# Low parts of one weight chunk from GpSimd to VectorE, with the value tiles' order changed on TensorE and ScalarE

**Profiler page.** How to read it: one execution, slowest core, us unless ns; L and a number is a source line. 1 busy time by engine, 2 the same in 40 slices (tenths; PEclk the granted TensorE clock), 3 DMA queues, 4 the chain that set the end, 5 groups by cost and what they waited for, 6 DMA issues and landing times.

```text
span 478.9 us, 9895 instructions; the slowest of 8 cores (463.6 to 478.9 us)
## 1 busy us (share of the span) xinstructions
PE 453.4 (95%) x3633; PEld 325.7 (68%) x3633; DVE 300.7 (63%) x560; ACT 158.3 (33%) x318; POOL 141.7 (30%) x104
## 2 busy tenths in 40 slices
PE   4999999999899969999899999999998999999997
PEld 4777773788778737887678888878855455554553
DVE  1894286779789997888754475556554766740310
ACT  2970253385532343442523122222222333422010
POOL 0000100133676797754732133344230110010000
PEclk9799999999999997999955599999998999999999
DMA  7982104662234243333221504443297979801001
GB/s 136 290 239 66 44 1 111 178 199 84 59 69 143 67 130 112 109 112 108 82 87 41 150 1 133 140 152 127 68 320 188 338 257 283 313 25 48 0 10 37
DMA packets 26543, 60.56 MB, mean 126 GB/s; under 512 B 7288, under 2 KB 7680, under 8 KB 26496
## 3 DMA queue, kind: packets, MB, share of 16 engines
q1 hardware_dynamic: 21888, 43.15, 30.3%
q0 software_dynamic: 4608, 16.78, 11.4%
HBM read 57.78 MB, written 2.14 MB: 125 GB/s over the span
## 4 chain that ended last, share of the span: by engine, by line
PE 69%; DVE 17%; issue 5%; DMA 4%; ACT 3%; POOL 1%; DVEq 0%; SPq 0%; ACTq 0%; POOLq 0%
PE ps L1522 24%; PE ps L1859 9%; PE ps L1515 5%; DVE big L968 4%; PE ps L2055 3%; PE ps L2034 3%; DVE sc L1139 2%; PE ps L1548 2%; DMA big<-in_xT 2%; DVE kwork L1190 2%; PE ps L1939 2%; PE ps L1841 2%; PE ps L1692 2%; DVE ps L1189 2%; PE ps L1677 2%
## 5 line engine op out<-in xcount | busy, mean ns | idle before, releaser
L526 POOL TENSOR_TENSOR sm<-sm,half 128x8 f32<-128x8 f32 (+3 forms) x18 | 23.0, 1280 | 164.5 <-DVE sm L986 68.7
L1522 PE MATMUL ps<-whi,xhi 128*128 128x512 f32 x128 | 59.0, 461 | 3.8 <-POOL wlo L392 3.8
L1522 PE MATMUL ps<-xhi,whi 128*128 128x512 f32 x128 | 53.3, 416 | 4.4 <-DVE xlo L1035 4.4
L1522 PE MATMUL ps<-wlo,xhi 128*128 128x512 f32 x128 | 53.9, 421 | 0.0
L1522 PE MATMUL ps<-whi,xlo 128*128 128x512 f32 x128 | 53.8, 420 | 0.0
L1522 PE MATMUL ps<-xlo,whi 128*128 128x512 f32 x128 | 50.9, 398 | 0.0
L1522 PE MATMUL ps<-xhi,wlo 128*128 128x512 f32 x128 | 50.9, 398 | 0.0
L968 DVE SCALAR_TENSOR_TENSOR big<-vmem,cst,big 128x1024 f32<-128x1024 f32 x24 | 39.0, 1627 | 2.5 <-ACT utail L688 0.6
L1522 PEld LDWEIGHTS ps<-whi,xhi 128*128 128x128 f32 x128 | 26.0, 203 | 15.3 <-issue 10.7
L1522 PEld LDWEIGHTS ps<-xhi,whi 128*128 128x128 f32 x128 | 24.7, 193 | 11.5 <-issue 7.1
L392 POOL TENSOR_TENSOR wlo<-wraw,whi 128x512 fp32r<-128x512 f32 x16 | 29.4, 1871 | 8.3 <-ACT whi L659 8.3
(11 more groups left out here) (385 smaller groups left out, 895.9 us busy)
## 6 DMA issues: line engine op xcount, KB each, us to landing
wraw<-in_w_chunks SPq DMA_DIRECT2D x48, 256.0 KB, 3.3
wmem<-in_w_chunks SPq DMA_DIRECT2D x16, 512.0 KB, 9.0
wraw<-in_w_chunks SPq DMA_DIRECT2D x8, 512.0 KB, 6.8
big<-in_w_out SPq DMA_DIRECT2D x8, 512.0 KB, 6.7
big<-in_xT SPq DMA_DIRECT2D x7, 512.0 KB, 9.4
big<-in_w_up_b SPq DMA_DIRECT2D x4, 512.0 KB, 10.9
xmem<-in_w_up_a SPq DMA_DIRECT2D x4, 512.0 KB, 9.2
big<-in_xT SPq DMA_DIRECT2D x2, 256.0 KB, 9.3
```

The source lines that it names most:

```text
L526: return nc.gpsimd.tensor_tensor(dst, src, n, ALU.pow).then_inc(signalled(signal), 1)
L1522: ins = T.matmul(dst, left[u], right[v], start=first and i == 0, stop=last and i == 2, **more)
```

**Starting point.**

| what | value |
|---|---|
| time, median of 3 runs | 479.36 us (478.13 to 479.54) |
| the profiled execution: its own time | 480.58 us |
| its span on core 3, the slowest | 478.9 us |
| span of the fastest core | 463.6 us |
| mean granted TensorE clock, core 3 and fastest core | 0.947 and 0.993 |
| TensorE matmul busy in the span | 453.4 us (95%) |
| VectorE busy | 300.7 us (63%) |
| GpSimd busy | 141.7 us (30%) |
| a low part on GpSimd (128x512), x16 | mean 1871 ns |
| a low part on VectorE (128x512), x6 in 100 to 240 us | mean 861 ns |
| VectorE multiplication of two 128x1024 operands in SBUF, 218 us | 1.22 us |
| one convolution tap on VectorE, 157.94 us | 1.29 us |

**Computes.**

```python
proj = h @ w_in
aq, ak, av, az, bq, bk, bv, bz, bb, ba, ga, gb = jnp.split(proj, ...)
av = av.reshape(n, t, A_HEADS, A_HD)             # attention values
...
y = y + full[:, i:i + t] * w[i]                  # short convolution, then jax.nn.silu(y)
...
amat = lmat + jnp.eye(CHUNK)
sol = lax.linalg.triangular_solve(amat, rhs, ...) # gated DeltaNet, by chunks
```

**Modification.** Chunk AV's low parts are made on VectorE, three slices after the taps of feature 6, five after `evac(7)`; the SiLU of feature 6 moves ahead of `scores(2)`. GpSimd goes on from key page 3 to key page 4. ScalarE makes AV's high parts 3 to 7 ahead of the last `tap3`. TensorE transposes DeltaNet's values in tiles 2 to 5, not 1 to 4; all of value tile 6 is done ahead of the relay, and units 0 to 2 of value tile 7 ahead of the first lift.

```diff
-        return {BK: ("wlo_dve", 0), BV: ("wlo_dve", KD), AV: ("wlo_pool", 0), AK: ("wlo_pool", KD)}[n]
+        return {BK: ("wlo_dve", 0), BV: ("wlo_dve", KD), AV: ("wlo_dve", 2 * KD), AK: ("wlo_pool", 0)}[n]
...
# GpSimd
-        for k in range(KD):
-            weights_lo(po, nc.gpsimd, AV, k)
         for g in range(SCORED, ALONE):
             score(g)
...
# ScalarE
-        weights_hi(AV, 3, RIDING)
+        weights_hi(AV, 3, KD)
         tap3(7)
-        weights_hi(AV, RIDING, KD)
         tanh(7)
...
         for t in range(1, NT):
-            if t <= 4:
-                scale_values(2 * t - 2)
-            if t == 5:
+            if 2 <= t <= 5:
+                scale_values(2 * t - 4)
+            if t == 6:
...
             value_tile(t)
-            if t <= 4:
-                scale_values(2 * t - 1)
+            if 2 <= t <= 5:
+                scale_values(2 * t - 3)
...
# VectorE
         conv_taps(6)
+        for k in range(3):
+            weights_lo(dve, V, AV, k)
+        conv_silu(6)
         scores(2)
         evac(7)
-        conv_silu(6)
+        for k in range(3, KD):
+            weights_lo(dve, V, AV, k)
         conv_taps(7)
         scores(3)
...
# TensorE
         value_tile(0, 0, KD)
-        for t in range(1, 5):
+        value_tile(1, 0, KD)
+        for t in range(2, 6):
             value_tile(t, 0, 4)
-            values_token_major(2 * t - 2)
+            values_token_major(2 * t - 4)
             value_tile(t, 4, KD)
-            values_token_major(2 * t - 1)
-        value_tile(5, 0, 4)
+            values_token_major(2 * t - 3)
+        value_tile(6, 0, 2)
...
-        value_tile(5, 4, KD)
-        value_tile(6, 0, 4)
+        value_tile(6, 2, KD)
         pe.wait_ge(*once("x_inv"))
         relay()
...
         running_sums(OWN, 2).then_inc(once("gcO_ready")[0], 1)
-        value_tile(6, 4, KD)
+        value_tile(7, 0, 3)
...
         lift(0, 0)
-        value_tile(7, 0, 3)
         lift(0, 1)
         value_tile(7, 3, 6)
```

More of the change, by code:

```diff
@@ L823, in _ @@
                 ins.then_inc(once("q2sq")[0], 1)
-            if t == 6:
+            if t == OWN:
                 act.wait_ge(*once("gcO_ready"))
                 nc.scalar.activation(rv, hbank(2), ACT.Exp).then_inc(once("egO_ready")[0], 1)
-            if t == OWN:
                 lift(0)
```

**After the run.** The kernel now needs 1.6% less time.

The changed kernel took 476.66 us (median of 10 runs, 468.82 to 485.61); the kernel before, in the same comparison, 479.76 us (10 runs, 478.06 to 483.75). The ratio is 0.9844, with a 95% interval of 0.9794 to 0.9895: faster by 1.6% as it stands. All ratios here leave out runs more than 1.5% above their kernel's fastest and runs with one die slowed as a whole; in this comparison that drops five of the changed kernel's twelve, of 479.0 to 485.6 us, and none of the kernel before's ten, so the ratio flatters the change. The medians of the ten timed runs each, with nothing left out, stand at 0.9935, and the median of the seven runs kept is 472.9 us. Both belong to the result.

A forecast was written before the change was run, and what follows sets the result against it. The kernel was taken to alternate between TensorE's multiplying and VectorE's chain of waits from 160 to 240 us. From 479.4 us, 2 us less for the clock and 0.6 us more for VectorE gave 478.0 us, range 473.0 to 483.5.

The forecast's parts named there:

- VectorE's chain: VectorE, 160 to 240 us: eight subtractions add 5 to 7 us, contention returns; inversion starts 0 to +1.5 us later.
- TensorE's saving: TensorE's three waits for GpSimd go, 3.8 us in all; little reaches the end, some 3 us stand near 182 us.
- The clock: Around 220 to 260 us: thin stretch starts earlier, low clock falls partly on work waiting anyway; 2 us gained.
- forecast of no clear change: Whole kernel: 478.0 us against 479.4 us; chance of landing within 0.3% put at 0.25.
- The strongest way to a slower kernel: Idle time gathered near 182 and 220 to 228 us lengthens clock dips; with VectorE's 1.5 us, 483 us.

The follow-up runs named there:

- repeated comparison: The changed kernel as it is, timed again beside the kernel before in a later comparison: 478.18 us against 478.03 us, ratio 1.0041.

**Why the prediction was partly right and still missed.**

**VectorE's chain.** Predicted: eight more subtractions of 5 to 7 us, some 6 us of contention returned, 0 to 1.5 us later at the inversion. (5 to 7 us less 5.8 us is -0.8 to 1.2 us; the stated range is a little off its own terms.) Measured: 6.34 us for the subtractions, 4.35 us back on six taps and 0.8 us on a SiLU, 1.0 us more up to the inversion. Right. The Trainium skill, in "SBUF — State Buffer", section "SBUF: two separate sides", says that a VectorE instruction with two SBUF inputs and a GpSimd instruction that reads SBUF lock one shared port pair against each other. The trace agrees: a tap, which reads two SBUF operands, took 1.9 to 2.2 us beside GpSimd's low parts and 1.35 us without them; a key page reduction, which reads one SBUF operand, took 1.21 us both times.

**TensorE's saving.** Predicted: three waits of 1.3 us for GpSimd go, and some 3 us of waiting for the last SiLU come instead; the second lift of stage 1, the last matmuls ahead of a long dense stretch that wait for VectorE, keeps its time. Measured: 2.8 us of waiting for ScalarE's first value tile, and that lift at a median of 239.3 us over the eight cores, against 238.6 us before. Right: 3.8 us of waits taken away were worth nothing at that lift.

**The clock.** Predicted: the thin stretch starts earlier, low clock then falls partly on work that waits anyway, and that is worth 2 us. The direction was right, and this term is the step that failed. The 2 us were not worked out from any row, and they stood for an overlap, as though the long stretch only moved; that TensorE's wait ahead of the lift could itself bring it on was not considered. What happened is that it went away: in the profiled kernel before, seven of eight cores ran at half clock for 6.8 to 34.1 us behind 236 us, and in the changed kernel seven of eight had none. On the slowest core the 34.1 us had cost 13.9 us (239.2 us from the lift to the end, against 225.3 us on the one core without them). The changed kernel's early half-clock time, 3.4 to 6.9 us at 224 to 236 us, ended before the lift, and it slowed down just the work that would otherwise have ended in a wait of 1.6 us for VectorE, so that TensorE reached the lift waiting 0.8 us at most. Between the two profiled executions, the slowest core's time from the lift to the end fell by 6.2 us (239.2 to 233.0 us), where the prediction had 2 us. With that the forecast of no clear change missed in the first comparison: 7.5 us (ratio 0.9844 of 479.8 us) over the runs that the ratio uses, 3.1 us between the medians of all timed runs. The repeated comparison came out as forecast, 478.2 us against 478.0 us, but by luck: the pause told of below, which the prediction does not hold, brought late low clock on again.

**The strongest way to a slower kernel.** Predicted: gathered idle time makes the low stretches longer, 483 us. It did not in the profiled run: half-clock time from 176 to 220 us was 3.4 us on seven cores and 6.9 us on the eighth (0 to 6.9 us before), and 3.4 to 6.9 us from 220 to 236 us, and the second lift of stage 1 started 0.7 us later in the median.

**The main cause of the outcome** is half clock (a granted clock of 0.50) behind the second lift of stage 1 (called late low clock here), of which the change takes away one trigger and leaves another. The trigger that it takes away is TensorE's wait of 1.6 us just ahead of that lift. In the kernel before, the one core of eight without that wait had no late low clock. On five of the seven with it the clock fell 0.8 to 3.0 us after the wait; on the other two it fell some 7 us after it, behind a pause of 2.3 us. The second trigger, which stays, is that pause: TensorE stops in the middle of one sample unit near 242 us, for a reason that the profile does not name.

Kernels with and without each of the two show what they are worth; times are medians of all runs, ratios those of the runs kept. With the wait and with pauses, the kernel before took 477.5 and 478.0 us. With nothing of the change and the wait filled, by seven matmuls that nobody reads, the wait was 0.2 us at most, no core paused, and it took 469.4 us against 477.5 us (ratio 0.9897) without late low clock on any core. With hardly a wait but with pauses, the repeated change took 478.2 us against 478.0 us (1.0041). The changed kernel with eight matmuls in the earlier wait, which the new order of tiles had made, had no pause, but the later wait was back at 0.8 to 2.2 us, with late low clock on six cores: 477.4 us against 477.5 us (1.0004). With both waits filled the later one was 0.2 us at most, no core paused, and it took 470.6 us against 478.0 us (0.9902). So without both triggers the kernel is 1.0% faster, with the change or without it; moving the low parts to VectorE shows no gain of its own.

Low clock early (220 to 236 us) and late stand in for each other, unless a pause comes. In the five profiled kernels without added matmuls, all 12 cores without half clock at 220 to 236 us had it late, from 3.4 to 34.1 us. Of the 28 cores with it, six had 10 us or more of it late, and these six are just the ones that paused by 1.5 us or more. Why equal waits of 1.6 us were followed, in the kernel before, by 10.2 us of it on one core and by 34.1 us on another, neither of which paused, is open. So is how short a wait is harmless: in the changed kernel with the old order of tiles around the lifts 0.5 us was followed by late low clock, and in the changed kernel 0.4 to 0.8 us on four cores was not.

**Why the gain is not firm.** In the three profiled kernels with the new tile order and nothing added, six of 24 cores paused by 1.5 to 3.5 us, and these six had late low clock of 10 us or more, which began only after the pause had begun. Each of them spans 470 us or more, and the other 18 less. The time is that of the slowest of eight. The five runs of the changed kernel from 479.0 to 485.6 us in the first comparison, which were not profiled, fit this: their slowest cores had mean clocks of 0.958 to 0.965. In every kernel with added matmuls the pause is absent; whether the added instructions moved it away was not tried apart, so part of what filling the wait gave may be the pause's. Why the kernel before ran at 478 to 484 us in the first comparison, and mostly at 472 to 484 us in the later ones, on two chips, isn't known.

**What to carry to other kernels.**

Before pricing a removed wait, look at each core's granted clock in the stretch behind it, and compare cores of the same run: the one core without low clock showed here what 13.9 us of the slowest were. A short wait of TensorE just ahead of a long dense stretch can cost many times its length (1.6 us of waiting, up to 13.9 us here). Waits of 0.5 to 2.8 us some 10 us earlier cost nothing at the lift: its median start was 239.3 us with them left and 239.2 us with them filled. So move such a wait, or fill it with matmuls nobody reads. Where the time is that of the slowest of eight cores, count late cores over many runs, since one trigger left in place is enough to hide a gain.

**What the hardware showed that was not expected.**

Adding work to an idle TensorE made the kernel before 1.0% and the changed one 1.4% faster, while added work at the earlier of two waits alone left no gain over the kernel before (1.0004). Once low, the clock stayed low on a TensorE without a wait: on core 3 of the kernel before it was 0.51 from 240 to 260 us at 20.00 us busy of 20. The Trainium skill, in "TensorE: Matmul & The Clock Gate", section "What's actually happening", says that the engine's clock is throttled by default and that "activity releases the throttle"; the trace agrees, in that each stretch of late low clock looked at here followed a wait or a pause of TensorE.

The pause under `issue` falls behind the same matmul, the fifth of eight of one sample unit, wherever it was looked up. Timeline of TensorE on core 5 of the changed kernel:

```profile
240.84 0.39 PE L1515 MATMUL ps<-wraw,xcol 128*1 128x128 f32 x5
243.47 0.59 PE L1515 MATMUL ps<-wraw,xcol 128*1 128x128 f32 x3 [2.24 <-issue]
243.99 0.80 PE L1522 MATMUL ps<-whi,xhi 128*128 128x512 f32 x1
```

The next matmuls, at 0.80 and then 0.63 us instead of 0.50 and 0.40 us, are already at the low clock. The clock was 1.00 up to 243 us, so it fell inside the pause and did not bring it on. What ends the pause stays open.
